# Modulation columns through four homes, ScalarE copying the rotary key rows, and three reorderings in the second block

### Which function is being tuned?

```python
# first block: six modulation vectors from the condition
sh1, sc1, g1, sh2, sc2, g2 = split(silu(c) @ w_mod + b_mod, 6)
hx = modulate(rmsnorm(x), sh1, sc1); hc = modulate(rmsnorm(ctx), csh1, csc1)
proj = hx @ w_in          # q latent, na q, kv latent, rotary key kr, na k, na v
q_m = rmsnorm(q_lat) @ w_uq;  kn, v_m = split(rmsnorm(kv_lat) @ w_ukv)
k_m = concat([kn, broadcast(apply_rope(kr), all 8 heads)])
x = x + g1 * (concat([attention(q_m, k_m, v_m), neighbourhood_attention]) @ w_out)
x = x + g2 * mixture_of_16_experts(modulate(rmsnorm(x), sh2, sc2))
# second block
z = rms_norm(rmsnorm(x)) @ w_in_2           # u, v_a, q, k, v, f
c = cumsum(log_sigmoid(f + f_bias))         # added to the scores of the second attention
x = x + concat([spatial_gating(u, v_a), forgetting_attention(q, k, v, f)]) @ w_out_2
x = rms_norm(x + conv_ffn(rms_norm(x)))
```

### What was edited?

From the column load for place 17 on, loads alternate between halves of slots 4 and 5, so that four homes are in use; SyncE waits for the sums of the home's own previous load instead of the previous load's start. The sums move: some ahead of the low parts of products 12 and 13, the last four from products 21, 28, 30 and 32 to 19 and 21. ScalarE makes the four key copies ahead of its eviction of nav 0, in place of GpSimd. In the second block all eight sums of squares are issued together ahead of the last strip of `va`, `f` goes ahead of `q` 0, and four low parts of the attention move from steps 6, 7, 8, 11 to 8, 9, 12, 13 (and one from 12 to 14).

```diff
--- before.py
+++ after.py
@@ -100,10 +100,10 @@
 N_BEFORE_LAT = 12
 W_IN = {"ql": (0, QL), "naq": (QL, 512), "kvl": (QL + 512, 288), "nak": (QL + 800, 512), "nav": (QL + 1312, 512)}
 
-PROD2 = ([("va", i, "A") for i in range(2)] + [("u", i, "A") for i in range(2)] + [("q", 0, "D"), ("f", 0, "D"),
+PROD2 = ([("va", i, "A") for i in range(2)] + [("u", i, "A") for i in range(2)] + [("f", 0, "D"), ("q", 0, "D"),
          ("k", 0, "D"), ("q", 1, "D"), ("rows", 0, "D"), ("cq", 0, "D")] + [("nck", i, "A") for i in range(4)] + [("k", 1, "D")]
          + [("v", i, "A") for i in range(2)] + [(kind, i, "D") for i in range(2, 4) for kind in ("q", "k")])
-BANK2 = [0, 1, 2, 3, 5, 4, 0, 6, 1, 1, 4, 5, 0, 6, 7, 6, 7, 6, 7, 6, 7]
+BANK2 = [0, 1, 2, 3, 4, 5, 0, 6, 1, 1, 4, 5, 0, 6, 7, 6, 7, 6, 7, 6, 7]
 SCORE_BANK = (0, 1, 5)
 SG_BANK = (2, 3)
 OUT_BANK = [[0, 1, 2, 0, 1, 2, 0, 1], [6, 7, 1, 0, 2, 3, 6, 5]]
@@ -195,15 +195,21 @@
 N_COL = 32
 COL_BLOCKS = (0, 1, N_COL - 1) + tuple(range(2, N_COL - 1))
 COL_LOADS = (("A", 0, 2), ("A", 2, 1), ("4a", 3, 2), ("4b", 5, 2), ("A", 7, 2), ("4a", 9, 2), ("4b", 11, 2), ("4a", 13, 2),
-             ("4b", 15, 2), ("4a", 17, 2), ("4b", 19, 2), ("4a", 21, 2), ("4b", 23, 2), ("5a", 25, 2), ("5b", 27, 2),
+             ("4b", 15, 2), ("5a", 17, 2), ("5b", 19, 2), ("4a", 21, 2), ("4b", 23, 2), ("5a", 25, 2), ("5b", 27, 2),
              ("5a", 29, 2), ("5b", 31, 1))
-COL_ADDED = {9: range(0, 3), 10: range(3, 6), 11: range(6, 9), 12: range(9, 12), 13: range(12, 15), 15: range(15, 21),
-             17: range(21, 28), 21: (28,), 28: (29,), 30: (30,), 32: (31,)}
+COL_BEFORE = {12: range(9, 13), 13: (13, 14)}
+COL_ADDED = {9: range(0, 3), 10: range(3, 6), 11: range(6, 9), 13: (15, 16), 15: range(17, 21), 17: range(21, 28),
+             19: (28,), 21: (29, 30, 31)}
 
 
 def column_load(at):
 
     return max(m for m in range(len(COL_LOADS)) if COL_LOADS[m][1] <= at)
+
+
+def column_home_free(m):
+
+    return max([COL_LOADS[n][1] + COL_LOADS[n][2] for n in range(m) if COL_LOADS[n][0] == COL_LOADS[m][0]], default=1)
 
 
 def column_landing(at):
@@ -621,15 +627,15 @@
             column_loads(6)
             sp.wait_ge(lat_ss, 1)
             ukv_load(1)
-            for m in range(7, 13):
-                sp.wait_ge(col_sum, COL_LOADS[m - 1][1])
+            for m in range(7, 15):
+                if m == 9:
+                    sp.wait_ge(*through(L_NAV))
+                sp.wait_ge(col_sum, column_home_free(m))
                 column_loads(m)
-            sp.wait_ge(*through(L_NAV))
-            column_loads(13, 14)
             sp.wait_ge(col_sum, 25)
             issue(L_OUT, w_out[0])
             for m in (15, 16):
-                sp.wait_ge(col_sum, COL_LOADS[m - 1][1])
+                sp.wait_ge(col_sum, column_home_free(m))
                 column_loads(m)
             def expert_load(i, j, done=None):
                 stage, half, e = j // 4, j // 2 % 2, j % 2
@@ -769,14 +775,6 @@
         @block.gpsimd
         def _(pool):
 
-            def rope_rows(h):
-                return slice(32 * rope_group(h), 32 * rope_group(h) + 32)
-
-            pool.wait_ge(shifted_lo, 2 * KD)
-            pool.wait_ge(kr_done, 1)
-            for h in range(4):
-                nc.gpsimd.tensor_copy(kT[rope_rows(h), h:H:4, :],
-                                      kr[rope_rows(h), :].unsqueeze(1).broadcast_to([32, 2, 512]))
             pool.wait_ge(prod_ready, NAV_DONE)
             for h in range(4):
                 other = 32 * (rope_group(h) ^ 1)
@@ -786,7 +784,7 @@
             for half in range(2):
                 pool.wait_ge(ATT[0]["scores"], 4 * (half + 1))
                 if half == 0:
-                    pool.wait_ge(kr_spread, 1)
+                    pool.wait_ge(kr_spread, 2)
                 pool.dma_start(arena[:, 2048 * half:2048 * (half + 1)],
                                bias_d[:, 2048 * half:2048 * (half + 1)]).then_inc(in_pool, 16)
                 pool.wait_ge(in_pool, 16 * (half + 1))
@@ -970,6 +968,13 @@
                 if (kind, i) == ("nak", 2):
                     act.wait_ge(col_sum, 3)
                 if (kind, i) == ("nav", 0):
+                    act.wait_ge(shifted_lo, 2 * KD)
+                    act.wait_ge(kr_done, 1)
+                    for h in range(4):
+                        rows = slice(32 * rope_group(h), 32 * rope_group(h) + 32)
+                        ins = nc.scalar.activation(kT[rows, h:H:4, :], kr[rows, :].unsqueeze(1).broadcast_to([32, 2, 512]),
+                                                   ACT.Copy)
+                    ins.then_inc(kr_spread, 1)
                     act.wait_ge(col_sum, 9)
                 if e == "A":
                     out_of_psum(n)
@@ -1529,7 +1534,7 @@
             keys_end = [p[:2] for p in PROD].index(("kn", 3)) + 1
             pe.wait_ge(prod_a, total(PROD[:keys_end], "A"))
             pe.wait_ge(prod_d, total(PROD[:keys_end], "D"))
-            pe.wait_ge(kr_spread, 1)
+            pe.wait_ge(kr_spread, 2)
 
             A = ATT[0]
 
@@ -1873,10 +1878,9 @@
                 for k in range(KD):
                     c = cs_[k // 2]
                     part_hi, part_lo = chunk_part(w_hi, CHUNK2, c)[:, k % 2, :], chunk_part(w_lo, CHUNK2, c)[:, k % 2, :]
-                    if k > 0:
-                        mixer_sum(k - 1)
                     if k == KD - 1:
-                        mixer_sum(k)
+                        for m in range(KD):
+                            mixer_sum(m)
                     pe.wait_ge(chunk_hi[1], c + 1)
                     pe.wait_ge(h2_hi_done, k + 1)
                     for i in range(2):
@@ -1959,8 +1963,8 @@
             mixer_spread()
             product2("u", 0, (2, 3))
             product2("u", 1)
+            product2("f", 0)
             product2("q", 0)
-            product2("f", 0)
             product2("k", 0)
             pe.wait_ge(f_copied, 2)
             product2("q", 1)
@@ -2327,6 +2331,7 @@
                     for k in range(2):
                         V.scalar_tensor_tensor(kvlat[:, k, :], kvlat[:, k, :], v_("g_kva", k), bank[5][:, :], ALU.mult, ALU.mult
                                                ).then_inc(lat_done, 1)
+                sum_columns(COL_BEFORE.get(n, ()))
                 for c in chunks_after(CHUNK1, n):
                     chunk_to_lo(0, CHUNK1, c)
                 if e == "D":
@@ -2706,12 +2711,12 @@
                 V.scalar_tensor_tensor(xT[:, k, :], xT[:, k, :], v_("g_final", k), bank[7][:, 0:T],
                                        ALU.mult, ALU.mult).then_inc(y_made, 1)
             layer_norm_end()
+            forget()
             chunk_to_lo(1, CHUNK2, 10)
+            forget_end()
             dve.wait_ge(f_copied, 2)
             head_rows("q", 0)
-            forget()
             chunk_to_lo(1, CHUNK2, 11)
-            forget_end()
             head_rows("k", 0)
             chunk_to_lo(1, CHUNK2, 12)
             head_rows("q", 1)
@@ -2741,7 +2746,7 @@
 
             def beside_attention(s):
                 evicted = {6: ("q", 2), 7: ("k", 2), 10: ("q", 3), 11: ("k", 3)}
-                split = {3: 16, 4: 17, 5: 18, 6: 19, 7: OUT2, 8: OUT2 + 1, 11: OUT2 + 2, 12: OUT2 + 3}
+                split = {3: 16, 4: 17, 5: 18, 8: 19, 9: OUT2, 12: OUT2 + 1, 13: OUT2 + 2, 14: OUT2 + 3}
                 if s in evicted:
                     head_rows(*evicted[s])
                 if s in split:
```

### What did one profiled run look like?

How to read it: one execution, slowest core, us unless ns; L and a number is a source line. 1 busy time by engine, 2 the same in 40 slices (tenths; PEclk the granted TensorE clock), 3 DMA queues, 4 the chain that set the end, 5 groups by cost and what they waited for, 6 DMA issues and landing times.

```text
span 751.6 us, 10895 instructions
## 1 busy us (share of the span) xinstructions
PE 720.3 (96%) x4129; PEld 500.5 (67%) x4132; DVE 452.3 (60%) x776; ACT 328.5 (44%) x579; POOL 83.9 (11%) x87
## 2 busy tenths in 40 slices
PE   8899998999998999999999999999999999999997
PEld 3597886654785343354354256877889888888885
DVE  1597788899555211221131156978768999998543
ACT  2474212587524001110110046755556777777333
POOL 0000041033000000000000000040001344434000
PEclk9999999999999999999999999999999999999999
DMA  9995769736178999999999997106305455495101
GB/s 376 399 384 238 281 228 370 274 109 228 60 283 336 389 424 428 427 405 427 428 430 420 420 426 296 84 1 249 116 1 180 169 212 203 148 426 228 57 1 56
DMA packets 21259, 199.50 MB, mean 265 GB/s; under 512 B 2369, under 2 KB 2881, under 8 KB 4833
## 3 DMA queue, kind: packets, MB, share of 16 engines
q1 hardware_dynamic: 20304, 195.35, 64.8%
q0 software_dynamic: 624, 3.28, 1.3%
q10 hardware_dynamic: 288, 0.30, 0.1%
HBM read 197.86 MB, written 1.05 MB: 265 GB/s over the span
## 4 chain that ended last, share of the span: by engine, by line
PE 72%; DVE 11%; DMA 11%; ACT 3%; issue 2%; POOL 1%; SPq 0%; DVEq 0%; ACTq 0%; POOLq 0%
PE banks L1796 12%; PE banks L2070 10%; PE banks L2112 8%; PE banks L1334 6%; PE banks L1833 6%; DMA ring<-in_w_up 5%; PE banks L2074 5%; DMA ring<-in_w_col 2%; PE banks L1751 2%; DMA ring<-in_w_mod 2%; PE banks L1579 2%; PE banks L1580 2%; PE banks L1581 2%; DVE w_lo L2161 2%; DVE nmax L2355 2%
## 5 line engine op out<-in xcount | busy, mean ns | idle before, releaser
L2161 DVE TENSOR_TENSOR w_lo<-ring,w_hi 128x1024 fp32r<-128x1024 f32 (+1 forms) x123 | 147.5, 1204 | 52.8 <-ACT w_hi L1192 24.1
L1796 PE MATMUL banks<-ring,att 128*64 128x512 f32 x448 | 112.9, 593 | 3.0 <-DMA ring<-in_w_up 2.8
L2070 PE MATMUL banks<-h_both,w_hi 128*128 128x512 f32 x320 | 80.1, 392 | 0.0
L1796 PEld LDWEIGHTS banks<-ring,att 128*64 128x64 f32 x448 | 38.2, 137 | 61.8 <-issue 54.8
L890 ACT ACTIVATE w_hi<-ring 128x1024 fp32r<-128x1024 f32 x50 | 51.8, 1052 | 29.9 <-PE banks L1334 18.2
L2070 PEld LDWEIGHTS banks<-h_both,w_hi 128*128 128x128 f32 x320 | 57.5, 189 | 10.3
L2575 DVE TENSOR_TENSOR front<-front,banks 128x512 f32<-128x512 f32 x8 | 5.5, 687 | 95.9 <-PE banks L1796 95.9
L1187 ACT ACTIVATE w_hi<-ring 128x1024 fp32r<-128x1024 f32 x44 | 46.3, 1052 | 8.3 <-PE banks L2096 4.5
L2074 PEld LDWEIGHTS banks<-h_both,w_lo 128*128 128x128 f32 x320 | 43.7, 190 | 3.1
L2074 PE MATMUL banks<-h_both,w_lo 128*128 128x256 f32 x320 | 44.6, 282 | 0.0
L2548 DVE SCALAR_TENSOR_TENSOR ysb_lo<-banks,slot_w,ysb_hi 128x512 fp32r<-128x512 f32 x16 | 12.0, 750 | 52.2 <-ACT ysb_hi L1092 28.9
(11 more groups left out here) (398 smaller groups left out, 1530.4 us busy)
## 6 DMA issues: line engine op xcount, KB each, us to landing
ring<-in_w_up SPq DMA_DIRECT2D x21, 2048.0 KB, 9.8
ring<-in_w_down SPq DMA_DIRECT2D x9, 2048.0 KB, 12.9
ring<-in_w_in SPq DMA_DIRECT2D x8, 2048.0 KB, 18.7
ring<-in_w_gate SPq DMA_DIRECT2D x8, 2048.0 KB, 15.0
ring<-in_w_col SPq DMA_DIRECT2D x13, 1024.0 KB, 5.7
ring<-in_w_up SPq DMA_DIRECT2D x12, 1024.0 KB, 7.9
ring<-in_w_down SPq DMA_DIRECT2D x9, 1024.0 KB, 13.9
ring<-in_w_out SPq DMA_DIRECT2D x4, 2048.0 KB, 8.2
```

The costliest lines, as they stand in the source:

```text
L1796: last = nc.tensor.matmul(bank[2 + j][CAP * e:CAP * (e + 1), :], xs[:, k, at:at + CAP], gate_or_up(n + e, k, odd), start=(k == (4 if turne ...
L2070: nc.tensor.matmul(dst.rearrange("p (a t) -> p a t", a=2), granule(w_hi, j, g)[:, k, :], h2_both[:, :, k, :], start=(k == 0), stop=False, ...
L2161: return V.tensor_tensor(dst, src, high.bitcast(F32), ALU.subtract)
```

### How long did it take before?

| | us |
|---|---|
| median of 3 runs (range) | 754.61 (753.75 to 755.84) |
| the profiled execution, its time / its span | 753.44 / 751.6 |
| TensorE busy | 720.3 (96%) |
| VectorE busy | 452.3 (60%) |
| ScalarE busy | 328.5 (44%) |
| GpSimd busy | 83.9 (11%) |

### What did the forecast say?

The prediction took TensorE, almost never idle, to set the time, with the experts bound by TensorE and DMA at once. It summed 754.6 - 4.5 - 1.5 = 748.6 us, range 744.8 to 752.6.

### What happened to the run time?

Run time went down by 1.5%.

The changed kernel takes 743.97 us (743.41 to 744.62, 4 runs) against 755.23 us (753.75 to 756.27, 4 runs) before: a ratio of 0.9853, 95% interval 0.9833 to 0.9873, 11.3 us faster. The forecast was 748.6 us, with a range from 744.8 to 752.6 us. The spans of the two profiled executions differ by 10.0 us (751.6 and 741.6).

A forecast was written before the change was run, and what follows sets the result against it.

The forecast's parts named there:

- 4.5 us for the first block: First block: VectorE reaches the eviction of `ur` 1 about 4 us earlier, removing TensorE's 3.6 us wait; about -4.5 us.
- 1.5 us for waits in the second: Second block: `f` ahead of `q` removes a 0.7 us wait, moved low parts some of 2.3 us; about -1.5 us together.
- the sums of squares in one run would change little: Second block, sums of squares issued in one run: claimed to change little, with no size given.
- the clock behind one: Clock granted at 0.90 over 16 us behind TensorE's 3.6 us wait; most of the missing 1.6 us expected back.
- its way to slower: Last three column sums wait for loads behind output weights; evictions hold up TensorE by over 3.6 us: 757.5 us; slower 0.05.
- the gain would last: Experts, bound by TensorE and DMA at once: compute and loads both move earlier together, so the gain lasts to the end.

### Why the forecast had the direction right and the size too small

**The main cause: eight sums of squares taken out from between the strips of `va`, 4.2 us.** The forecast added up 4.5 us for the first block and 1.5 us for waits in the second, 6.0 us in all. The step that failed was the sentence that the sums of squares in one run would change little: it put this term at nothing and gave no reason. Its other terms were waits of TensorE and the clock behind one, and in the strips of `va` TensorE does not wait; but it was busy there with work that another order makes cheaper. With the sums in one run as the only edit to the kernel before, the time fell from 755.1 to 751.5 us; with the sums alone put back between the strips of the changed kernel, it rose from 744.0 to 747.9 us. From the first low-part product of `va` to the picks (the products that read the sums) it was 16.0 us with the sums between the strips and 11.9 us with them in one run, in both kernels.

**What makes a run of them cheap.** Two things, and both were measured. Each sum is a float32 product with 32 weight columns, and the eight go to four column groups (32 of the array's 128 columns each). With all eight on one column group the run took 3.57 us in place of 1.00 us: sums on different groups that follow one another work side by side. And a lone sum between strips on all 128 columns cost 0.75 us, where a sum with 128 weight columns in the same place cost 0.44 us: about 0.3 us goes with each passage to the narrow product and back. In the trace the weights of the narrow sum are loaded only as the sum itself starts, those of the wide one 0.24 us earlier, beside the product ahead of it. Seven such passages were made before and one is made now. The kernel with the run on one group makes one passage and has no sums side by side, and its strips took 14.5 us; so fewer passages bring 16.0 - 14.5 = 1.5 us (net: before, the last two sums already followed each other on two groups, and cost 0.76 us together), and four groups side by side bring 14.5 - 11.9 = 2.6 us. The Trainium skill's page "TensorEngine Tiling (Array Packing)", section "Key Properties", says that changing the tiling mode drains TensorE, and that different tiles work in parallel; the 0.3 us a passage and the 1.00 against 3.57 us agree with both.

**This could have been read before.** The trace of the kernel before held two groups of sixteen records with the same shape (128x32 weights, 256 columns): the sums, at 4.3 us busy, and the forget products behind them (the product of the residual with the forget weights), which stand in one run and took 1.1 us. The mean of one record was 391 and 385 ns, which hides it: records that overlap each keep their length, and only the busy time of the group, or the start of the next instruction, tells them apart. The two groups in the kernel before, with busy us and mean ns:

```profile
L1665 PE MATMUL banks<-att,g_sq 128*32 128x256 f32 x16 | 4.3, 391 | 0.0
L1956 PE MATMUL banks<-xT,wr 128*32 128x256 f32 x16 | 1.1, 385 | 0.0
```

**The first block: forecast -4.5 us, 3.7 us in the profiles.** The forecast had the eviction of `ur` 1 on VectorE come earlier and TensorE's wait for it vanish. Here the mechanism held. The GpSimd copies stretched the column sums on VectorE (2.04 us in place of 1.22), the eviction of `ur` 1 came late, and TensorE waited 3.6 us and then had a granted clock of 0.90 over 16 us. Both are gone: that eviction starts 5.7 us earlier (118.26 and 123.95 us), and the clock is at 1.00. The Trainium skill's page "SBUF — State Buffer", section "SBUF: two separate sides", says that a VectorE instruction with two SBUF inputs and a GpSimd instruction that reads SBUF take turns at a shared port pair. The stretched sums, 2.04 us beside the copies and 1.22 us without them, agree. With the copies back on GpSimd the changed kernel took 747.9 us, 3.9 us more, and its first attention began as late as before (142.7 us): the copies are most of this part. Up to 1.0 us of it may belong to a lower clock from 80 to 92 us in that profile, ahead of the copies, since a kernel with the copies on ScalarE and such a clock was 1.0 us late there. What the forecast had named as its way to slower did come, but small: the last three sums wait for columns behind the output weights, the eviction of `uq` 1 behind them comes only 1.5 us earlier than before (125.06 and 126.56 us), and TensorE waits 1.7 us for it. The loss of 3.6 us, its clock at about 1.7 us (the twelve recorded `uq` products behind the wait took 4.44 us before and 2.75 us after), less the new 1.7 us, make 3.6 of the 3.7 us.

**The gain lasted to the end.** The experts, bound by TensorE and DMA at once (122.95 of 125 us busy, DMA share 1.01), began 3.7 us earlier and ended 4.2 us earlier; that the gain would last was forecast. Of the 0.5 us more, 0.4 us is shorter waits for expert weights (2.4 us in place of 2.8).

**The second block's other parts: forecast -1.5 us, 1.6 us in the profiles, in another split.** Low parts at other attention steps took TensorE's wait for scaled scores from 2.3 to 0.9 us and the attention from 39.6 to 38.1 us; with the old steps put back it was 39.7 us. The order of `f` and `q` removed the 0.7 us wait for the forget gates, and another of 0.8 us, for a low part of weights, took its place: 0.1 us in all.

**What is left.** The profiles account for 10.0 us, the medians show 11.3 us. The rest fits the first block of the kernel before, where two profiled runs of the same first block began the attention 3.0 us apart; that is argued from those two, not isolated. It goes with the clock: of 22 executions of the kernel before, the fastest (751.06 us) had a mean granted clock of 0.999, the two slowest (758.3 us) 0.990; the four of the changed kernel lay between 0.996 and 0.999. What the four homes do apart from the copies was not isolated either: the kernel with the copies back is 7.2 us faster than before, of which the sums make 4.2 us and the low parts 1.5 us, so about 1.5 us is left for the homes, the order of the sums and the rest, though between the profiles nothing is left in the first block (142.7 and 142.6 us).

### What carries over to other kernels?

A busy engine is not an engine whose work has a fixed price: look for small products of another shape scattered between large ones, take the start-to-start steps around one of them, and compare with a place where the same shape stands in a run. Products on 32 weight columns pay here when they stand together and go to different column groups. Freeing an engine that shares a path with the late one (GpSimd beside VectorE) can be worth more than its own time, since a wait of TensorE can bring a lower clock behind it: here waits of 2.1 to 4.7 us did (0.83 to 0.90 over 126 to 142 us), and those of 1.3 to 1.7 us did not (1.00).

### What was not expected of the hardware?

- Within a run of 32-column products the order did not matter: with neighbours on the same column group (0, 4, 1, 5, ...) the eight took 1.02 us, as with neighbours on different ones (1.00 us). Only all eight on one group made it 3.57 us. How TensorE comes to overlap them was not tested.
- The clock behind a wait: 1.00 over 126 to 142 us behind a wait of 1.7 us, 0.89 behind 2.1 us and behind 2.4 us, 0.90 behind 3.6 us, 0.83 behind 4.7 us, in five kernels.
- In three of the eight profiles the granted clock was low from 80 to 92 us with TensorE busy for all 12.00 us: 0.86 with the sums in one run alone and with the copies back on GpSimd, 0.89 with the wide sums. In the other five it was 1.00. It fell near the end of, or right behind, a stretch of about 3 us in which TensorE makes 14 products of a single column each (28 records):

```profile
76.50 3.18 PE L1317 MATMUL banks<-con,att 128*128 128x1 f32 x28
```

  That is its row with the copies back on GpSimd, where the clock from 80 to 85 us was 0.66. The same products stand at the same place in all eight profiles, so why the clock fell there in three alone stays open.
